# Unit-matrix turns in the last item's pauses, and a regrouped final norm

### Which function is being tuned?

```python
def _rmsnorm(x, w):
    y = xf * lax.rsqrt(jnp.mean(xf * xf, axis=-1, keepdims=True) + RMS_EPS)
    return y * w

def expert_block(args):            # 128-row blocks, one expert e each
    xb, e = args
    return (jax.nn.silu(xb @ w_gate[e]) * (xb @ w_up[e])) @ w_down[e]

y = segment_sum(y_rows * row_w[:, None], row_tok, num_segments=N + 1)[:N]
x = x + y
return _rmsnorm(x, final_norm_w)
```

### What was edited?

In the last item TensorE transposes the unit matrix into a bank that nobody reads any more: four times before the last part of gate and up, twice before the turn, four times before the down product, twice before the combine. In every combine the four column groups now write token tile by token tile: banks 0 and 1 hold tile 0, banks 2 and 3 tile 1, and the second half of the matrix products waits for the first. In the last norm VectorE multiplies one tile by the norm weights while ScalarE squares the other, and the reciprocal root is multiplied in afterwards; ScalarE does half of tile 0. Tile 1 is stored first.

```diff
@@ stores (SyncE)
-            for t in range(NT):
-                sp.wait_ge(fin_out, t + 1)
+            for t in (1, 0):
+                sp.wait_ge(fin_out, NT - t)
+                if t == 0:
+                    sp.wait_ge(fin_half, 1)
                 sp.dma_start(out[0, t * P:(t + 1) * P, :], xs[:, t, :]).then_inc(out_done, 16)
@@ start_sums (TensorE)
-                    mm = pe.matmul(ACCB[n], ident[:, :], xs[:, :, T * n:T * n + T], start=True, stop=True)
+                    mm = pe.matmul(ACCB[n], ident[:, :], xs[:, n // 2, 512 * (n % 2):512 * (n % 2) + 512], start=True, stop=True)
@@ gate_up
                             if part.start == c:
+                                if n == 2:
+                                    spare_turns(4)
                                 pe.wait_ge(last_g[n], 16)
                                 pe.wait_ge(last_u[n], 16)
@@
-            def hidden_turn(i, j):
+            def spare_turns(n):
+
+                for _ in range(n):
+                    pe.transpose(GAB[:, 0:P], ident[:, :], ident[:, :])
+
+            def hidden_turn(i, j, last=False):
+                if last:
+                    spare_turns(2)
                 pe.wait_ge(gu_copied, 2 * i + (j + 1))
@@ down
+                if last:
+                    spare_turns(4)
                 pe.wait_ge(hid_v, 4 * i + (2 * j + 2))
@@
-            def combine(i, j):
+            def combine(i, j, last=False):
+                if last:
+                    spare_turns(2)
                 pe.wait_ge(y_copied, 2 * i + (j + 1))
                 pe.wait_ge(combined, 2 * i + (j + 1))
-                for t in range(NT):
+                for turn in range(NT):
+                    if turn:
+                        pe.wait_ge(comb_turn, 8 * i + (4 * j + 4))
                     for g in range(4):
-                        r = slice(32 * g, 32 * g + 32)
-                        mm = pe.matmul(ACCB[g][:, T * t:T * t + T], comb[r, j, P * t:P * t + P], ysb[r, j, :],
-                                       start=False, stop=True, skip_group_check=True)
+                        r, t = slice(32 * g, 32 * g + 32), (g + turn) % NT
+                        mm = pe.matmul(ACCB[2 * t + g // 2][:, T * (g % 2):T * (g % 2) + T], comb[r, j, P * t:P * t + P],
+                                       ysb[r, j, :], start=False, stop=True, skip_group_check=True)
+                        if not turn:
+                            mm.then_inc(comb_turn, 1)
                 mm.then_inc(comb_done, 1)
@@ last norm (ScalarE)
             for t in range(NT):
-                act.activation(last_sq.rearrange("p (b n) -> p b n", b=4), acc4[:, :, T * t:T * t + T], ACT.Square,
+                if t:
+                    act.wait_ge(fin_w, 1)
+                act.activation(last_sq[t].rearrange("p (b n) -> p b n", b=2), acc4[:, 2 * t:2 * t + 2, :], ACT.Square,
                                accum_out=ss[:, t:t + 1]).then_inc(fin_sq, 1)
-                act.wait_ge(fin_sq, t + 1)
+            act.wait_ge(fin_sq, 2)
             act.activation(ss[:, 2:4], ss[:, 0:2], ACT.Sqrt, bias=eps[:, :], scale=1.0 / D).then_inc(fin_root, 1)
+            act.wait_ge(fin_w, 2)
+            act.wait_ge(fin_rstd, 1)
+            act.activation(xs[:, 0, 0:512], xs[:, 0, 0:512], ACT.Copy, scale=ss[:, 4:5]).then_inc(fin_half, 1)
@@ last norm (VectorE)
             dve.wait_ge(fw_in, 16)
+            dve.wait_ge(comb_done, 2 * end + second + 2)
+            for t in (1, 0):
+                if t == 0:
+                    dve.wait_ge(fin_sq, 1)
+                dve.tensor_tensor(xs[:, t, :].rearrange("p (b n) -> p b n", b=2), acc4[:, 2 * t:2 * t + 2, :],
+                                  fw.rearrange("p (b n) -> p b n", b=2), ALU.mult).then_inc(fin_w, 1)
             dve.wait_ge(fin_root, 1)
             dve.reciprocal(ss[:, 4:6], ss[:, 2:4]).then_inc(fin_rstd, 1)
             dve.wait_ge(fin_rstd, 1)
-            for t in range(NT):
-                dve.scalar_tensor_tensor(xs[:, t, :].rearrange("p (b n) -> p b n", b=4), acc4[:, :, T * t:T * t + T],
-                                         ss[:, 4 + t:5 + t], fw.rearrange("p (b n) -> p b n", b=4),
-                                         ALU.mult, ALU.mult).then_inc(fin_out, 1)
+            dve.wait_ge(fin_w, 2)
+            dve.tensor_scalar(xs[:, 1, :], xs[:, 1, :], ss[:, 5:6], None, ALU.mult).then_inc(fin_out, 1)
+            dve.tensor_scalar(xs[:, 0, 512:], xs[:, 0, 512:], ss[:, 4:5], None, ALU.mult).then_inc(fin_out, 1)
```

More of the change, by code:

```diff
@@ L256, in build_trunk @@
         fw = xbuf[:, 0:D]
-        last_sq = xbuf[:, D:2 * D]
+        last_sq = [xbuf[:, D:2 * D], xbuf[:, 2 * D:3 * D]]
         slot = [ring[:, i, :, :, :].rearrange("p h c n -> p (h c n)") for i in range(RING)]
@@ L399, in build_trunk @@
         ml_y = sem("ml_y")
-        g_ready = sem("g_ready")
         u_ready = sem("u_ready")
@@ L442, in build_trunk @@
         comb_done = sem("comb_done")
+        comb_turn = sem("comb_turn")
         pick_v = sem("pick_v")
@@ L448, in build_trunk @@
         fin_out = sem("fin_out")
+        fin_half = sem("fin_half")
+        fin_w = sem("fin_w")
         out_done = sem("out_done")
@@ L1120, in item @@
                     gather(i + 1)
-                hidden_turn(i, j)
+                hidden_turn(i, j, last)
                 down(i, j, k, last)
-                combine(i, j)
+                combine(i, j, last)
             item(1, 0, (2, 0, 2, 0))
```

### Where does the old version spend its time?

The page is one execution under the profiler, slowest core; times in us unless marked ns, Lnnn a source line. Parts: engine busy times, 40 slices in busy tenths (PEclk is TensorE's granted clock), DMA queues, the critical chain, the costliest instruction groups (busy, mean ns, idle before and its releaser), DMA issues.

```text
span 1392.0 us, 26560 instructions
## 1 busy us (share of the span) xinstructions
PE 1124.8 (81%) x11197; PEld 805.5 (58%) x11197; DVE 541.5 (39%) x1259; ACT 341.6 (25%) x655; POOL 21.3 (2%) x54
## 2 busy tenths in 40 slices
PE   8999999999999887877677776777766777766665
PEld 6999999888888764544344443344433444434342
DVE  6667768976696642212211112111122111221112
ACT  5555656764643310000000000000000000000001
POOL 6000000000000000000000000000000000000000
PEclk9999999999999999988888899888988898988997
DMA  7555334445588789999999999999999999999995
GB/s 221 162 182 182 122 122 152 152 134 198 170 297 296 310 351 424 428 428 428 429 428 429 429 429 427 428 429 429 428 429 429 429 428 428 428 429 428 427 425 238
DMA packets 89374, 471.85 MB, mean 339 GB/s; under 512 B 10409, under 2 KB 43317, under 8 KB 65761
## 3 DMA queue, kind: packets, MB, share of 16 engines
q1 hardware_dynamic: 83264, 470.30, 83.8%
q10 hardware_dynamic: 5504, 0.50, 0.3%
q0 software_dynamic: 544, 0.17, 0.2%
HBM read 469.91 MB, written 1.05 MB: 338 GB/s over the span
## 4 chain that ended last, share of the span: by engine, by line
PE 49%; DMA 44%; DVE 2%; ACT 2%; issue 1%; SPq 1%; DVEq 0%; ACTq 0%
DMA ybuf<-in_w_up 25%; DMA ring<-in_w_up 19%; PE bank L1043 10%; PE acc L794 9%; PE acc L795 9%; PE acc L796 9%; PE bank L1015 3%; PE bank L1067 2%; PE acc L1077 1%; DMA ring<-in_w_out 1%; PE bank L960 1%; SPq L628 0%; SPq L570 0%; PE acc L890 0%; DVE ring_parts L1424 0%
## 5 line engine op out<-in xcount | busy, mean ns | idle before, releaser
L1875 DVE SCALAR_TENSOR_TENSOR tmpu<-acc,bank 128x128 f32<-128x128 f32 x63 | 18.1, 288 | 642.0 <-ACT acc L1363 642.0
L1043 PE MATMUL bank<-ring,acc 128*32 128x256 f32 x1312 | 188.0, 452 | 44.7 <-DMA ybuf<-in_w_up 38.7
L1043 PE MATMUL bank<-ybuf,acc 128*32 128x256 f32 x1344 | 198.9, 456 | 1.6 <-issue 1.6
L1424 DVE TENSOR_TENSOR ring_parts<-ring,ring_parts 128x1024 fp32r<-128x1024 f32 x136 | 160.3, 1220 | 44.8 <-ACT ring_parts L1172 44.8
L794 PE MATMUL acc<-hbuf_parts,ring_parts 128*128 128x256 f32 x512 | 148.2, 289 | 0.0
L1172 ACT ACTIVATE ring_parts<-ring 128x1024 fp32r<-128x1024 f32 x136 | 135.9, 1050 | 45.3 <-DMA ring<-in_w_branch 30.2
L1361 ACT ACTIVATE zu<-bank 128x256 f32<-128x256 f32 x63 | 24.2, 384 | 500.6 <-PE bank L1043 500.6
L795 PE MATMUL acc<-hbuf_parts,ring_parts 128*128 128x256 f32 x512 | 145.4, 284 | 0.0
L796 PE MATMUL acc<-hbuf_parts,ring_parts 128*128 128x256 f32 x512 | 145.3, 284 | 0.0
L1043 PE MATMUL bank<-hbuf,acc 128*32 128x256 f32 x672 | 100.1, 459 | 45.7 <-DMA ybuf<-in_w_up 43.7
L1043 PEld LDWEIGHTS bank<-ring,acc 128*32 128x32 f32 x1312 | 81.8, 125 | 92.1 <-issue 70.1
(11 more groups left out here) (392 smaller groups left out, 1600.5 us busy)
## 6 DMA issues: line engine op xcount, KB each, us to landing
ybuf<-in_w_up SPq DMA_DIRECT2D x41, 2048.0 KB, 37.8
ring<-in_w_in SPq DMA_DIRECT2D x51, 1024.0 KB, 5.2
mbuf<-in_w_down SPq DMA_DIRECT2D x21, 2048.0 KB, 35.5
ring<-in_w_gate SPq DMA_DIRECT2D x20, 2048.0 KB, 33.4
ring<-in_w_up SPq DMA_DIRECT2D x20, 2048.0 KB, 37.8
ring<-in_w_down SPq DMA_DIRECT2D x20, 2048.0 KB, 36.0
hbuf<-in_w_gate SPq DMA_DIRECT2D x20, 2048.0 KB, 33.4
ybuf<-in_w_down SPq DMA_DIRECT2D x20, 2048.0 KB, 36.1
```

What stands on the lines that cost most here:

```text
L1043: mm = pe.matmul(GUB[32 * g:32 * g + 32, T * j:T * j + T], xg[:, c, 32 * j:32 * j + 32], w, start=(c == 0), stop=(c == KC - 1))
L1424: dve.tensor_tensor(ring_parts[:, n % RING, 0, c, :], ring[:, n % RING, 0, c, :], ring_parts[:, n % RING, 1, c, :].bitcast(F32), ALU.subtr ...
L1875: dve.scalar_tensor_tensor(gt1[:, j, :, :], tht[:, j, :, :], 1.0, tr[:, :, 0:64], ALU.add, ALU.mult)\
```

### How long did it take before?

| what | value |
|---|---|
| time, median of 3 runs | 1389.51 us (1388.76 to 1390.32) |
| the profiled execution's own time | 1393.72 us |
| its span | 1392.0 us |
| TensorE busy, share of the span | 1124.8 us, 81% |
| VectorE / ScalarE busy | 541.5 us / 341.6 us |
| read from HBM | 469.91 MB; 428 GB/s in most slices of the expert stage |
| last item: pause before its last two gate/up chunks | 1.41 us, ended by the up weights |
| last item: pause before its turn | 0.49 us, ended by ScalarE's copy |
| last item: the two transposes of its turn | 0.66 us |
| granted TensorE clock, 1372.40 to 1375.00 us / 1375.00 to 1376.10 us | 1.00 / 0.76 |
| last combine's end to the first square | 1383.41 to 1383.43 us |
| one square of the last norm (128 x 1024) | 1.02 us |
| root / reciprocal | 0.30 us / 0.17 us |
| output transfers: slices of 0.66 us up to 1391.2 us | 396, 402, 408, 334 GB/s |

### What did the forecast say?

Weight transfers bound most of the expert stage, the chain after the last weights the end. Clock 2.65 us, minus 0.3 for overlong turns and combine, plus 0.3 for the norm: 1389.5 - 2.65, or 1386.9 us, range 1385.4 to 1389.5.

### What happened to the run time?

Change in run time: +0.8%.

The changed kernel takes 1401.85 us (median of 4 runs, 1400.91 to 1402.48) where the kernel before takes 1389.77 us (median of 4, 1388.76 to 1390.32): a ratio of 1.008, 95% interval 1.0067 to 1.0092. It is 12.1 us slower, and 1386.9 us was forecast. Its profiled execution took 1401.25 us at a span of 1399.5 us. That of the kernel before (1393.72 us) lies 4 us above its own median, so the two traces differ by 7.5 us only.

The account below looks back on a forecast made before the run.

Parts of the forecast that it names:

- the weight transfers set the pace: Over most of the expert stage, the transfers of weights were taken to determine the time; no size given.
- the extra wait in the combine is free there: Over most of the expert stage, the added wait inside each combine was to cost nothing.
- only what follows the last weights counts: After the last weights everything is one chain, so a microsecond saved in it is a microsecond of the kernel.
- the turns hold the clock and return 1.71 + 0.94 = 2.65 us: Last item: turns filling pauses keep the clock up, saving 1.71 us in the down product and 0.94 us in the combine.
- the split combine costs 0.2 us: In the combine, the second half now waits for the first; 0.2 us was taken off the gain.
- the regrouped norm is worth 0.3 us: In the last norm, both halves are ready about 1 us earlier, but only the earlier first start counts: about 0.3 us.
- Alternating the banks: In the last norm, the two squares ahead of the root alternate banks, at a cost of about 0.15 us.
- The multiply in SBUF: In the last norm, a multiply of about 0.8 us before the first result replaces half of 2.48 us.
- the likeliest slow case: Last item: clock falls anyway, turns outlast pauses by 0.6 + 0.35 us, combine waits 0.3 us longer: 1390.4 us; slower 0.05.

### Why was the prediction wrong?

**The main cause was not in the prediction at all: where the code lies.** The change adds instructions to TensorE's program, and with them the first and the third item behind the loop begin 232 and 246 instructions into a 256-instruction block instead of 175 and 136. TensorE jumps there, pauses about 6 us (as in the kernel before), runs 21 and 8 instructions, and pauses again for the next block, 3.52 and 4.58 us where it was 1.61 and 0.35 us. Behind the longer of these pauses the granted clock was 0.50 for another 4.7 us. Moved on by 36 instructions that never run, the same kernel takes 1390.57 us in place of 1401.85 us. The kernel before, moved to the bad places and otherwise untouched, takes 1398.18 us in place of 1390.09 us. That is 11.3 and 8.1 us from placing alone, against a whole loss of 12.1 us.

**That the weight transfers set the pace, that the extra wait in the combine is free there, and that only what follows the last weights counts.** Right inside the loop: item 57 of the changed kernel is as early as before (1302.0 and 1302.5 us), although the time from the start of a combine to the next item's first product grew from 1.07 us to 1.52 us. Wrong behind it, and this is the step that failed: the forecast put the stretch between the loop and the last weights at nothing. There TensorE stands for code, comes late, and is itself the pace: in the changed kernel the last item waited for no weights at all, where it had waited 1.41 us before. The trace of the kernel before holds a pause of 5.67 us marked "issue" on TensorE there; I had looked only at the last item, not at the items between the loop and it. The longer combines work the same way. Four of them lie between the loop and the last item, at 0.45 us each, 1.8 us together, which is more than the 1.41 us that the last item had to spare. Executions differ in this: with the longer combines and no turns, the last item of another trace still waited 0.38 and 1.54 us for weights. With the wait alone added to the kernel before, and the code behind the loop kept in one place, the trace has no wait for weights in the last item, and the time against the kernel before went from 0.9993 to 1.0009; the intervals overlap, so that this costs time is likely and not shown.

**That the turns hold the clock and return 1.71 + 0.94 = 2.65 us.** The mechanism is right and its size too large, and in the changed kernel the turns had nothing to do. With only the turns added to the kernel before, the clock stayed at 1.00, the down product took 2.3 us instead of 3.64 (its last quarter waited 0.17 us for weights), the combine 1.15 instead of 2.09; of the latter 0.2 us is lost, as the first square starts only at 1381.61 us, behind a table load and a small operation on ScalarE, where the combine ended at 1381.39 us. The stretch from the last up weights to the end became 2.1 us shorter in the traces, but the ratio (0.9994 against 0.9993) shows none of it. In the changed kernel the last item never waited for weights, and there the clock holds anyway: the kernel before, moved to the bad places, had a last down product of 1.93 us and a combine of 1.15 us with no turns. The trace of the changed kernel moved by 36 instructions has no such wait either. Without its turns, the code again in that place, the last item did wait in the trace, 1.54 us for down weights, and the down product took 3.33 us; even so the time was 1389.32 against 1390.57 us with the turns, and the intervals overlap. In the changed kernel the four turns inside the gate and up product lie on the path that sets the end; the chain of waits of the changed kernel has them:

```profile
1380.17 2.85 PE bank L1049 x48
1383.02 0.58 PE bank L1056 x4
1383.61 1.08 PE bank L1049 x16
```

**That the split combine costs 0.2 us.** It was 0.45 us: two groups of 0.71 us with 0.17 us between them in place of one of 1.15 us. The second group starts only when the first has ended.

**That the regrouped norm is worth 0.3 us.** Not settled. From the first square to the end of the span are 8.6 us before (1383.43 to 1392.0 us), and 8.5 us in all four traces of other kernels with the old norm. With the new norm it is 8.1 us in the changed kernel moved by 36 instructions (1381.69 to 1389.8 us), 8.1 us in the one without turns, and 8.7 us in the changed kernel itself (1390.84 to 1399.5 us). So two traces show a gain of 0.4 us and one none. Alternating the banks cost 0.11 us, forecast as 0.15 us: the second square starts 1.26 us behind the first, before 1.15 us. The multiply in SBUF took 0.75 us, forecast as 0.8 us.

**That the likeliest slow case was 1390.4 us.** The way to the other side that I named (clock lost all the same, turns outlasting the pauses) did not happen: the clock stayed at 1.00 in the last item. What did happen, the moved code, was in none of the cases that I had priced.

### What carries over to other kernels?

Where a program has more code than an engine keeps, and jumps while the transfer queues are full, the place of the jump's target in its 256-instruction block can be worth microseconds (8 and 11 of 1390 here): look for pauses marked "issue" in the middle of a product and for instruction packets in the same window, and compare an edit only with a version whose code behind it lies in the same place (dead code in a branch never taken does it). Before a small gain in the last stage is summed up, ask what each item behind the loop really waits for, since a cost that transfers hide inside a loop may be bare behind it. A clock held by filler work pays only where the pause would come; where the engine comes late and has no pause, the filler is work.

### What did the runs show of the hardware?

- At each of the two jumps behind the loop, with the weights moving at about 420 GB/s, TensorE stood 5.3 to 6.8 us up to its first product, in all eight traces. What the jump itself costs of this is not isolated. In four of the traces the profile names the weights as the end of at least one of these pauses, and inside the loop, where no instruction packet moved, weights alone made the first item of a pair wait 3.9 to 5.4 us. At the second jump of the changed kernel they had no part: its up weights, issued at 1302.58 us and 38.4 us under way, had landed before the pause of 6.04 us began at 1343.5 us. A block's end 25 instructions or fewer behind the target cost another 3.3 to 4.6 us. The instruction packet itself is small, 0.02 MB. That the fetch is so slow because of the weights ahead of it in the queues is likely, but no run took the weights away.
- The loop of about 1600 instructions ran from 650 to 1300 us without one instruction packet. The Trainium skill (Runtime: NRT & Kernel Launch, Instruction fetch mechanics) gives TensorE 128 KiB, or 2048 instructions, and this agrees. The Trainium skill also says, in the same section, that the cost of crossing a 16 KiB boundary is mostly hidden; here that holds only where enough instructions are left in the block behind a jump.
- Behind a pause of 4.5 us the granted clock was 0.50 for another 4.7 us of nearly unbroken work. So a fetch can cost more than its pause. From the first product of the two items to ScalarE's copy behind their gate and up product, the changed kernel took 10.10 and 11.79 us, where it was 7.52 and 6.23 us before. That is 8.1 us more, of which the two second pauses are 6.1 us.
